# Rows of peer_v gathered once for each expert of a core, by a list made on the chip

### What is the reference?

```python
scores = jnp.einsum('thpd,hpnd->thpn', qh, subkeys)
top_s, top_i = lax.top_k(scores, PEER_TOPK)
cand = top_s[:, :, 0, :, None] + top_s[:, :, 1, None, :]
best_s, best_c = lax.top_k(cand.reshape(T, PEER_HEADS, PEER_TOPK * PEER_TOPK), PEER_TOPK)
...
expert = i1 * N_KEYS + i2
gate = jax.nn.softmax(best_s.astype(jnp.float32), axis=-1).astype(u.dtype)
...
act = jax.nn.gelu(jnp.einsum('pd,phkd->phk', xb, pu[eb]), approximate=False)
return jnp.einsum('phk,phkd->pd', gbk * act, pv[eb])
```

### What was edited?

Order of the loads: the second weights of the modulation (g2) come wholly behind w_q. Gathers: first the 64 of peer_u, as before one for each pick, in 12 buffers; then 64 of peer_v, whose rows are given by a list `index`. The list is made on the chip: one-hot matrices of both halves of every expert's number (ScalarE), transposed and multiplied (TensorE) to a 128x128 map of the experts that any pick of this core names, a running count over it (VectorE) that gives each such expert a rank, a look-up of the rank of every pick, and from the rank a place in a 128 x 64 list. An expert that several picks name has one place. Places with no expert get the number 16384, which is beyond `bounds_check`. The dots no longer wait for themselves on VectorE: each tells `dotted`, which also frees its buffer. The look-ups come two groups of 4 tokens behind each of dots 26 to 33, the list behind dot 44. After the last dot the gelu of all 64 columns is one instruction, and the weights are summed by place, again with one-hot matrices, to `w_slot`; the sum over peer_v then runs over the 64 columns of the list.

```diff
-         + pair_loads("out0", "out2") + pair_loads("out1", "out3") + ada_loads("g2", 0, 8) + pair_loads("wq0", "wq2")
-         + pair_loads("wq1", "wq3") + ada_loads("g2", 8))
+         + pair_loads("out0", "out2") + pair_loads("out1", "out3") + pair_loads("wq0", "wq2") + pair_loads("wq1", "wq3")
+         + ada_loads("g2"))
 LOAD = {name: n for n, name in enumerate(LOADS)}
 SLOTS = 14
 JOINS = {0: list(range(8)), LOAD[("hin0", 0)]: [8, 9, 10, 11], LOAD[("gb0", 0)]: [12, 13]}
-LEAVES = {LOAD[("wq1", 0)]: 4}
+HOT_SLOTS = (12, 13)
...
-G_SLOTS = 15
-DIAGS = 8
+G_SLOTS = 12
+AT_RANK, AT_LOOK, AT_PLACE, AT_HOT, AT_INDEX = 24, 26, 34, 36, 44
+LOOK_ORDER = list(range(12, 16)) + list(range(12))
+G2_FIRST = 8
+ROW_CHUNK = 8
+ROUND = float(2 ** 23)
...
+            last_expert = pool.to_reg(NE - 1)
             for n, (table, j) in enumerate(GATHERS):
                 s = n % G_SLOTS
-                if n < G_SLOTS - 1:
-                    await_used(pool, sorted(LAST_USE)[n])
-                elif n < G_SLOTS:
-                    pool.wait_ge(job_done, JOB["keyB"] + 1)
+                if n < G_SLOTS:
+                    await_used(pool, gather_after[n])
+                elif GATHERS[n - G_SLOTS][0] == "u":
+                    pool.wait_ge(dotted, GATHERS[n - G_SLOTS][1] + 1)
                 else:
-                    pool.wait_ge(gather_free[s], n // G_SLOTS)
+                    pool.wait_ge(summed, GATHERS[n - G_SLOTS][1] + 1)
                 if table == "u" and j // TOPK + 1 > waited:
                     waited = j // TOPK + 1
                     pool.wait_ge(picked, waited)
-                pool.indirect_dma_start(gathered[s][:, :], None, (pu_d if table == "u" else pv_d)[:, :],
-                                        bass.IndirectOffsetOnAxis(ap=expert[:, j:j + 1], axis=0)
-                                        ).then_inc(gathered_in[s], 16)
+                if table == "u":
+                    pool.indirect_dma_start(gathered[s][:, :], None, pu_d[:, :],
+                                            bass.IndirectOffsetOnAxis(ap=expert[:, j:j + 1], axis=0)
+                                            ).then_inc(gathered_in[s], 16)
+                else:
+                    if j == 0:
+                        pool.wait_ge(index_made, 1)
+                    pool.indirect_dma_start(gathered[s][:, :], None, pv_d[:, :],
+                                            bass.IndirectOffsetOnAxis(ap=index[:, j:j + 1], axis=0),
+                                            bounds_check=last_expert, oob_is_err=False).then_inc(gathered_in[s], 16)
...
+            def one_hot(dst, minus, first, n, sem_made):
+
+                for t in range(n):
+                    order.mark(act.activation(dst[:, t, :], iota[:, :], ACT.Abs, bias=minus[:, first + t:first + t + 1]))
+                order.settle()
+                order.link(act.activation(dst[:, :, :], dst[:, :, :], ACT.Relu, scale=-1.0, bias=1.0))
+                act.sem_inc(sem_made, 1)
+
             act.wait_ge(const_made, 1)
-            for j in range(PICKS):
-                act.wait_ge(dotted, j + 1)
-                order.link(act.activation(acts[:, j:j + 1], dots[:, j:j + 1], ACT.Gelu))
-                order.link(act.activation(wgt[:, j:j + 1], acts[:, j:j + 1], ACT.Copy,
-                                          scale=gate[:, j // TOPK, j % TOPK:j % TOPK + 1]))
-                if j >= DIAGS:
-                    n = GATHER[("v", j - DIAGS)]
-                    act.wait_ge(gather_free[n % G_SLOTS], n // G_SLOTS + 1)
-                act.activation(diag[:, j % DIAGS, :], pair[:, :], ACT.Copy, scale=wgt[:, j:j + 1]).then_inc(diag_made, 1)
-                if 0 < j - ROW_PICK - ROW_LAG <= 2:
-                    i = j - ROW_PICK - ROW_LAG - 1
-                    copied(f"g2r{i}", row_kept["g2"], g2_row[:, i * CH:(i + 1) * CH], bank(f"g2r{i}"))
+            ready("ids")
+            order.link(act.activation(minus_id[:, :, :], bank("ids")[:, 0:2 * OWN].rearrange("p (s t) -> p s t", s=2), ACT.Copy,
+                                      scale=-1.0))
+            act.sem_inc(bank_free[BANK["ids"]], 1)
+            per_batch = BATCH // GROUP
+            for b in range(OWN // BATCH):
+                if b >= 2:
+                    act.wait_ge(m_added, per_batch * (b - 1))
+                one_hot(hot[b % 2], minus_id[:, 0, :], b * BATCH, BATCH, hot1_made)
+                for i in range(per_batch):
+                    if b:
+                        act.wait_ge(m_added, per_batch * (b - 1) + i + 1)
+                    one_hot(hot2[i], minus_id[:, 1, :], b * BATCH + i * GROUP, GROUP, hot2_made)
+                for i in range(BATCH // LOOK):
+                    copied(f"ht{b * BATCH // LOOK + i}", hot_t_kept, hot_t[b][:, i * LOOK:(i + 1) * LOOK, :],
+                           bank(f"ht{b * BATCH // LOOK + i}").rearrange("p (t n) -> p t n", t=LOOK))
+            act.wait_ge(job_done, JOB["m"] + 1)
+            for b in range(2):
+                one_hot(hot[b], minus_id[:, 1, :], b * BATCH, BATCH, hot1_made)
+            for i in range(2):
+                act.wait_ge(looked, 2 * i + 2)
+                one_hot(hot2[i], minus_id[:, 1, :], 2 * BATCH + i * GROUP, GROUP, hot2_made)
+            act.wait_ge(slot_made, 1)
+            for b in range(OWN // BATCH):
+                one_hot(hot[b], minus_p, b * BATCH, BATCH, hot_p_made)
+
+            order.link(act.activation(acts[:, 0:1], minus_p[:, 0:1], ACT.Gelu))
+            act.wait_ge(dotted, PICKS)
+            act.activation(acts[:, :], dots[:, :], ACT.Gelu).then_inc(acted, 1)
+            for g in range(OWN // GROUP):
+                copied(f"w{g}", w_kept, w_slot[:, :, g * GROUP:(g + 1) * GROUP].rearrange("p c t -> p t c"),
+                       bank(f"w{g}").rearrange("p (t c) -> p t c", t=GROUP))
+            kept_row("g2r", row_kept["g2"], g2_row)
...
+            def take_dot(j):
+                n = GATHER[("u", j)]
+                s = n % G_SLOTS
+                dve.wait_ge(gathered_in[s], 16 * (n // G_SLOTS + 1))
+                dve.scalar_tensor_tensor(gathered[s][:, :], gathered[s][:, :], 1.0, u2_twice[:, :], ALU.mult, ALU.mult,
+                                         accum_out=dots[:, j:j + 1]).then_inc(dotted, 1)
+
+            def rank_experts():
+
+                ready("m")
+                order.link(dve.tensor_scalar(chosen[:, :], bank("m")[:, 0:NK], 1.0, None, ALU.min))
+                dve.sem_inc(bank_free[BANK["m"]], 1)
+                order.link(dve.tensor_tensor_scan(rank[:, :], chosen[:, :], chosen[:, :], 0.0, ALU.add, ALU.max))
+                dve.sem_inc(counted, 1)
+                ready("base")
+                order.link(dve.tensor_copy(base_rank[:, :], bank("base")[:, 0:1]))
+                dve.sem_inc(bank_free[BANK["base"]], 1)
+                order.link(dve.tensor_scalar(rank[:, :], rank[:, :], base_rank[:, 0:1], -1.0, ALU.add, ALU.add))
+                dve.sem_inc(rank_made, 1)
...
+            def look_up(n):
+
+                g = LOOK_ORDER[n]
+                ready(f"look{n}")
+                if g < 12:
+                    dve.wait_ge(hot1_made, OWN // BATCH + g * LOOK // BATCH + 1) if g < 8 else dve.wait_ge(
+                        hot2_made, OWN // GROUP + (g - 8) * LOOK // GROUP + 1)
+                for i in range(LOOK):
+                    t = g * LOOK + i
+                    ones2 = hot[t // BATCH][:, t % BATCH, :] if g < 8 else hot2[t // GROUP % 2][:, t % GROUP, :]
+                    order.mark(dve.scalar_tensor_tensor(junk[:, i, :], bank(f"look{n}")[:, i * NK:(i + 1) * NK], 1.0, ones2,
+                                                        ALU.mult, ALU.mult, accum_out=rank_t[:, t:t + 1]))
+                order.settle()
+                dve.sem_inc(bank_free[BANK[f"look{n}"]], 1)
+                dve.sem_inc(looked, 1)
...
+            def hot_experts(g):
+
+                if g >= 4:
+                    dve.wait_ge(hot_e_used, g - 3)
+                e = hot_e[g % 4]
+                order.link(dve.tensor_tensor(e[:, :, CHUNKS:], *one_of_chunks(g), ALU.is_equal))
+                order.link(dve.tensor_tensor(e[:, :, 0:CHUNKS], e[:, :, CHUNKS:],
+                                             e_t[:, g * GROUP:(g + 1) * GROUP].unsqueeze(2).to_broadcast([P, GROUP, CHUNKS]),
+                                             ALU.mult))
+                dve.sem_inc(hot_e_made, 1)
+
+            def list_experts():
+
+                ready("slots")
+                n, e, none = (index_f[:, i, :] for i in range(3))
+                order.mark(dve.tensor_scalar(n, bank("slots")[:, CHUNKS:2 * CHUNKS], 1.0, None, ALU.max))
+                order.mark(dve.tensor_scalar(none, bank("slots")[:, CHUNKS:2 * CHUNKS], 0.0, float(NE), ALU.is_equal, ALU.mult))
+                order.settle()
+                order.link(dve.reciprocal(n, n))
+                order.link(dve.scalar_tensor_tensor(e, bank("slots")[:, 0:CHUNKS], -1.0, n, ALU.mult, ALU.mult))
```

(175 more changed lines are left out.)

93 lines of the change are left out of this document (55 added, 38 removed).

### What does the profiler show before the change?

One profiled execution on the slowest core, in us unless ns is written; L12 is line 12 of the kernel. 1 busy time (PEld: TensorE's weight loads), 2 busy tenths in 40 slices (PEclk: granted clock), 3 DMA queues, 4 the chain that ended last, 5 costly groups with the idle time before them and its releaser, 6 DMA issues.

```text
span 1002.6 us, 8758 instructions; the slowest of 8 cores (998.6 to 1002.6 us)
## 1 busy us (share of the span) xinstructions
PE 667.5 (67%) x2856; PEld 243.3 (24%) x2856; DVE 270.4 (27%) x422; ACT 143.0 (14%) x324; POOL 183.0 (18%) x157
## 2 busy tenths in 40 slices
PE   0665677999889989997877535556454555565453
PEld 0311034566255532232223101111111111111111
DVE  4100003103131010002312685333323333333334
ACT  0620043101011010020022111111111111111110
POOL 4000000000000000000000325734434343434200
PEclk9977569599888868887869855765677765655675
DMA  9999999999999999999999999999999999999991
GB/s 261 336 335 340 339 341 317 341 340 339 329 333 334 339 340 322 341 336 337 332 340 338 331 336 336 334 332 339 340 318 341 342 335 331 331 344 333 325 342 50
DMA packets 46437, 327.10 MB, mean 326 GB/s; under 512 B 5977, under 2 KB 5977, under 8 KB 6771
## 3 DMA queue, kind: packets, MB, share of 16 engines
q1 hardware_dynamic: 26157, 189.56, 56.5%
q0 software_dynamic: 18560, 134.23, 39.7%
q10 hardware_dynamic: 1676, 2.75, 0.9%
HBM read 325.99 MB, written 0.52 MB: 326 GB/s over the span
## 4 chain that ended last, share of the span: by engine, by line
DMA 63%; PE 28%; DVE 3%; issue 2%; SPq 2%; ACT 1%; POOL 1%; DVEq 0%; ACTq 0%; POOLq 0%
DMA gathered<-peer_v,expert 25%; DMA slot<-w_ada 17%; DMA gathered<-peer_u,expert 11%; DMA slot<-w_in 7%; PE ps L1024 5%; PE ps L957 5%; PE ps L1003 4%; PE ps L1166 4%; DMA slot<-w_q 3%; PE ps L1245 2%; PE ps L1118 2%; PE ps L1006 2%; SPq L401 2%; PE ps L977 1%; PE ps L1055 1%
## 5 line engine op out<-in xcount | busy, mean ns | idle before, releaser
L1245 PE MATMUL ps<-gathered,diag 128*64 128x512 f32 x512 | 204.7, 944 | 170.5 <-DMA gathered<-peer_v,expert 170.5
L456 POOL DMA_INDIRECT gathered<-peer_u,expert x64 | 89.4, 1397 | 675.5 <-DVEq L877 540.6
L885 DVE SCALAR_TENSOR_TENSOR gathered<-gathered,u_twice 128x2048 f32<-128x2048 f32 x64 | 146.7, 2292 | 236.2 <-DMA gathered<-peer_u,expert 233.0
L957 PE MATMUL ps<-slot,cond_pad 128*32 128x512 f32 x768 | 135.8, 816 | 103.8 <-DMA slot<-w_ada 103.8
L1245 PEld LDWEIGHTS ps<-gathered,diag 128*64 128x64 f32 x512 | 50.6, 193 | 324.4 <-issue 324.3
L456 POOL DMA_INDIRECT gathered<-peer_v,expert x64 | 83.0, 1297 | 80.5 <-PE ps L1245 40.7
L957 PEld LDWEIGHTS ps<-slot,cond_pad 128*32 128x32 f32 x768 | 22.1, 124 | 187.4 <-issue 186.6
L593 ACT ACTIVATE acts<-dots 128x1 f32<-128x1 f32 x64 | 13.0, 203 | 312.8 <-DVEq L888 312.6
L627 DVE TENSOR_TENSOR mods<-ps,mods 128x512 f32<-128x512 f32 x6 | 4.2, 692 | 129.7 <-PE ps L957 129.7
L1003 PE MATMUL ps<-slot,u_own 128*64 128x512 f32 x128 | 38.6, 734 | 0.3 <-DMA slot<-w_in 0.3
L1166 PE MATMUL ps<-p_n,xn 128*128 128x256 f32 x128 | 37.2, 456 | 1.8 <-DVEq L756 1.8
(11 more groups left out here) (225 smaller groups left out, 434.6 us busy)
## 6 DMA issues: line engine op xcount, KB each, us to landing
slot<-w_ada SPq DMA_DIRECT2D x96, 1024.0 KB, 22.5
slot<-w_in SPq DMA_DIRECT2D x44, 1024.0 KB, 21.5
slot<-w_out SPq DMA_DIRECT2D x16, 1024.0 KB, 21.9
slot<-w_q SPq DMA_DIRECT2D x16, 1024.0 KB, 28.6
xn<-x_nat SPq DMA_DIRECT2D x4, 1024.0 KB, 12.3
slot<-w_kt SPq DMA_DIRECT2D x4, 1024.0 KB, 18.8
sk_t<-subkeys ACTq DMA_DIRECT2D x1, 1024.0 KB, 11.7
gathered<-peer_u,expert POOLq DMA_INDIRECT x64, 42.4
```

What stands on the lines that cost most here:

```text
L456: pool.indirect_dma_start(gathered[s][:, :], None, (pu_d if table == "u" else pv_d)[:, :], bass.IndirectOffsetOnAxis(ap=expert[:, j:j + 1] ...
L885: order.link(dve.scalar_tensor_tensor(gathered[s][:, :], gathered[s][:, :], 1.0, u2_twice[:, :], ALU.mult, ALU.mult, accum_out=dots[:, j:j ...
L957: mm = pe.matmul(ps[32 * c:32 * c + 32, ADA_BANK, :], cond_pad[:, k, :], w[:, c, :], start=k == 0, stop=k == KD - 1)
L1245: mm = pe.matmul(outs[c], diag[:, j % DIAGS, :], gathered[s][:, c * CH:(c + 1) * CH], start=j == 0, stop=j == PICKS - 1)
```

### How fast was the old version?

| | |
|---|---|
| time, median of 3 | 994.62 us |
| the profiled execution, its own time | 1004.5 us |
| its span on the slowest core | 1002.6 us |
| DMA over the span | 326 GB/s, 327.10 MB |
| of it the queue of the gathers | 134.23 MB |
| TensorE busy, VectorE busy | 67%, 27% |
| gathers of peer_u, of peer_v | 64, 64, of 1 MB each |
| the same from issue to landing | 42.4 us (peer_u, median) |
| first gather issued, first dot started, last dot started | 563.4, 590.4, 979.3 us |
| first and last product with rows of peer_v started | 610.6, 987.6 us |
| VectorE, one pass over 128x512 | 0.69 to 0.75 us |
| one head's picking on VectorE | 543.2 to 554.0 us |

### Faster or slower?

Slower: a run takes 1.5% more time than it did.

The changed kernel is slower: 1.0149 times the time of the kernel before (95% interval 1.0116 to 1.0182), about 15 us. Four runs took 1009.93, 1011.23, 1022.38 and 1029.38 us (median 1016.81) beside 994.88 us, and a further one 1007.88 us; the two long ones were disturbed on one die and are not in the ratio, which rests on the other three.

The account below looks back on a forecast made before the run. DMA was taken to bound the gathers: last dot near 797 us, weight stage some 22, sums from 820 for 140, tail 14, a span near 977; predicted 970 us, 8 times in 10 between 948 and 1000.

Parts of the forecast that it names:

- Bytes taken away: In the 64 peer_v gathers: 70% of the rows remain, 2.2 us a gather, 60 us fewer of DMA.
- The peer_u gathers, at 3.1 us, end near 785: First 64 gathers, before the sums: DMA brings each in 3.1 us, so they end near 785 us.
- The weight stage: Between last dot (797) and sums (820): eight rounds of two 0.7 us passes, products and copies, some 22 us.
- VectorE's backlog: During the dots: some 40 us of list work puts VectorE up to 25 us behind; 12 buffers mostly absorb it.
- The sums over peer_v: Last stage, on TensorE: 2.15 us a chunk at clocks 0.81 to 0.89, 140 us with g2 rows, ending near 960 to 965.
- The feared way: TensorE at low clock throughout the sums: 64 chunks take 218 us, time near 1044; slower by over 0.5% had 0.14.
- The sum: Whole span: sums start near 820, take 140 us, tail adds 14 us; near 977 against 1002.6, 25 us less.

### Why was the prediction wrong?

The prediction was 970 us, faster; the kernel got slower, by 1.5%, to about 1010 us, some 40 us above the forecast. The main cause: the change held back the first gathers behind other work on TensorE, DMA stood partly idle for 90 us, and that alone is worth 29 us. A second one, worth 28 us, is the stage between the dots and the sums over peer_v, which the forecast had, but too short.

- **Bytes taken away: right.** It took an estimated 70% of the peer_v rows to remain and 60 us of DMA to go. 68% remain, 21.5 MB or 64 us less. With all rows fetched again, and the first cause below taken away, the kernel took 1033.04 instead of 983.61 us, 49 us more.
- **"The peer_u gathers, at 3.1 us, end near 785": the step that failed, and the main cause.** It took DMA to stay at its rate from the weights into the gathers. The change puts the last 8 of the 16 pieces of g2 (the modulation's second weights, which TensorE sums) between four batches of one-hot products. A batch takes about 18 us, most of it for ScalarE to make the matrices, and the slots of these pieces are the buffers of the first gathers. DMA fell to 0.68 of busy from 560 to 600 us and to 0.34 from 600 to 650 us, where it was 0.99 before, and the last dot ended at 838 us, not near 797. With all 16 pieces summed ahead of the products, and nothing else changed, DMA is at 0.99 in both stretches, the last dot ends at 809 us and the time is 983.61 us, 1.4% below the kernel before and 29 us below the changed one.
- **The weight stage, mis-sized.** The stage between the last dot and the first sum, in which the weights are summed by place, was put at some 22 us, with buffers that cover part. It took 34 us (838 to 872 us). The 22 us are eight rounds, 11 us of them for two passes on VectorE each, so 1.4 us a round was left for products and copies; the products alone took 3.4 us a round, 27.5 us in all at a granted clock of 0.50. Without the eight rounds, which the result needs, the kernel took 983.67 us, 28 us less. Each of the two causes is larger than the 15 us that the change lost; taking away either one turns the result round.
- **VectorE's backlog, taken to be mostly absorbed by the 12 buffers.** In the changed kernel it costs little: with each dot taken over half of its columns the time fell by 9 us. With all g2 pieces first it does bind: the last dot ended at 809 us where the sum had 797, DMA fell to 0.77 and 0.80 from 700 to 800 us, and half of the columns gave 26 us. So the buffers absorb less than the sum took them to. There, too, the sum counted what the list puts on VectorE but not that VectorE waits for it: behind dot 24 it stood still for 12 us until the map of experts was made.
- **The sums over peer_v, too slow in the sum.** It had 140 us, from clocks of 0.81 to 0.89. They took 123 us (872 to 995 us) at a granted clock of 0.98, that is at the higher level, 2.4 GHz, nearly throughout. The feared way, the low clock throughout the sums, did not come. (Its 218 us are worked out with 3.4 us a chunk, where the record of 0.45 us that the prediction reads gives 3.6 us a chunk, or 230 us.)
- **The sum.** 820 as the start of the sums was 52 us too early and 140 us for them was 17 us too long; that makes 35 us, and the forecast span of 977 becomes 1012 where 1009.7 was measured. Of the 52 us, 41 are the late last dot and 11 the longer stage. The rest of the distance to 970 is that the span of before, 1002.6 us, lay 8 us above the median and the forecast took that off, while the span after is about the 1010 us measured.

What stays open: how much of the weight stage could be hidden or made cheaper with the computation intact was not tried, nor how much of it is due to the low clock, nor a lighter form of the look-ups or a later place for them. The 51 us gained with both causes taken away (959.59 us) leave part of the work out and are a bound, not a kernel.

### What carries over to other kernels?

When buffers pass from one use to the next, the last reader of the old contents sets when the new traffic starts: look at what stands ahead of that reader on its engine, not only at the bytes. Here moving eight short sums of weight pieces (2 us for each two) ahead of products that wait for ScalarE was worth 29 us. And a change that saves bytes by making two overlapped stages follow each other has to be priced with the stage between them, in which DMA fills its buffers and stands still.

### What did the runs show of the hardware?

GpSimd took about twice as long to issue a gather while VectorE ran dots back to back. From 802 to 839 us in the changed kernel its 17 issues took 1.93 to 2.01 us each, and 0.94 us where VectorE had no such work (at 597 us). The timeline after, first a dot on VectorE, then issues on GpSimd:

```profile
802.95 2.29 DVE L954 SCALAR_TENSOR_TENSOR gathered<-gathered,u_twice 128x2048 f32<-128x2048 f32 x1
```
```profile
804.12 1.94 POOL L490 DMA_INDIRECT gathered<-peer_u,expert  x1 [0.27 <-issue]
806.33 1.94 POOL L490 DMA_INDIRECT gathered<-peer_u,expert  x1 [0.27 <-issue]
```

The issues follow each other at 2.21 us, the pace of the dots, so each seems to wait for one. The Trainium skill, "SBUF — State Buffer", section "SBUF: two separate sides", says that VectorE and GpSimd share a port pair, an exclusive lock, and that a VectorE instruction with two SBUF inputs takes it against a GpSimd instruction that reads SBUF; a dot has two such inputs. The trace agrees, with 1.94 against 0.94 us; no run here moved a dot's operand to test it. Dots over half of the columns did shorten the issues: with all g2 pieces first, the median issue of a peer_u gather took 1.45 us beside full dots and 0.95 us beside half ones. The long issues cost little at this place, since DMA was 0.95 busy from 800 to 840 us.

A gather's places beyond the bound cost next to nothing in DMA here: the packets are as many as before, 18560, yet the queue's share fell from 39.7% to 32.9% of the span, in step with its bytes (by this share and the spans to 0.835, by the bytes to 0.839).
